# Four reorderings of instructions in an eight-core macaron decoder layer in float32

**Profiler page.** One profiled execution on the slowest core, in us unless ns is written; L12 is line 12 of the kernel. 1 busy time (PEld: TensorE's weight loads), 2 busy tenths in 40 slices (PEclk: granted clock), 3 DMA queues, 4 the chain that ended last, 5 costly groups with the idle time before them and its releaser, 6 DMA issues.

```text
span 922.2 us, 11603 instructions; the slowest of 8 cores (918.3 to 922.2 us)
## 1 busy us (share of the span) xinstructions
PE 906.3 (98%) x4446; PEld 760.3 (82%) x4446; DVE 668.8 (73%) x998; ACT 455.8 (49%) x705; POOL 7.4 (1%) x23
## 2 busy tenths in 40 slices
PE   7999999999999999999999999999999999999996
PEld 6987888888888888888888888888889998758885
DVE  5799767677676767667558877678835876779996
ACT  7744434343434344433444444466633634588773
POOL 0000000000000000000000000000200000000000
PEclk9999999999999999999999999999999999999999
DMA  8122233633331333322898322332402424789970
GB/s 265 57 69 103 101 138 104 204 109 113 121 103 69 125 105 113 103 69 80 301 309 298 114 85 92 124 128 81 148 6 92 173 98 174 240 293 308 340 265 23
DMA packets 28440, 134.69 MB, mean 146 GB/s; under 512 B 2561, under 2 KB 2625, under 8 KB 16866
## 3 DMA queue, kind: packets, MB, share of 16 engines
q1 hardware_dynamic: 27746, 132.45, 42.2%
q10 hardware_dynamic: 288, 0.79, 0.3%
q0 software_dynamic: 352, 0.73, 0.2%
HBM read 113.25 MB, written 20.71 MB: 145 GB/s over the span
## 4 chain that ended last, share of the span: by engine, by line
PE 94%; DVE 3%; DMA 1%; issue 1%; ACT 1%; SPq 0%; DVEq 0%; ACTq 0%
PE ps L1823 89%; PE ps L2047 1%; DMA x_nat<-in_x 1%; DVE w_cols L1155 1%; PE ps L1860 1%; PE ps L2110 1%; PE ps L2161 0%; PE ps L2049 0%; PE ps L2131 0%; DVE minus_max L1631 0%; PE ps L2153 0%; PE ps L2243 0%; PE ps L2112 0%; DVE y_low L1152 0%; DVE pt L1155 0%
## 5 line engine op out<-in xcount | busy, mean ns | idle before, releaser
L1823 PE MATMUL ps<-xc_T,op 128*128 128x512 f32 x960 | 224.4, 389 | 1.0 <-ACT part L684 1.0
L1823 PE MATMUL ps<-xc_B,op 128*128 128x512 f32 (+1 forms) x1008 | 216.8, 371 | 3.2 <-DVE xc_B L1155 3.2
L1823 PEld LDWEIGHTS ps<-xc_T,op 128*128 128x128 f32 x960 | 180.1, 188 | 38.8 <-ACT part L684 1.4
L1823 PE MATMUL ps<-op,op 128*128 128x512 f32 x924 | 209.6, 389 | 0.0
L1823 PEld LDWEIGHTS ps<-xc_B,op 128*128 128x128 f32 x1008 | 177.8, 191 | 35.4 <-DVE xc_B L1155 3.6
L1823 PEld LDWEIGHTS ps<-op,op 128*128 128x128 f32 x924 | 173.4, 188 | 36.0
L684 ACT ACTIVATE op<-raw 128x512 fp32r<-128x512 f32 x205 | 127.1, 624 | 89.3 <-PE ps L1823 86.6
L1155 DVE TENSOR_TENSOR op<-raw,op 128x512 fp32r<-128x512 f32 x205 | 139.4, 686 | 39.6 <-ACT op L684 39.3
L684 ACT ACTIVATE part<-ps 128x512 f32<-128x512 f32 x80 | 47.9, 598 | 123.7 <-PE ps L1823 123.7
L684 ACT ACTIVATE op<-zone 128x512 fp32r<-128x512 f32 x77 | 48.6, 631 | 101.1 <-PE ps L1823 98.8
L1155 DVE TENSOR_TENSOR op<-zone,op 128x512 fp32r<-128x512 f32 x77 | 53.1, 690 | 47.6 <-ACT op L684 47.4
(11 more groups left out here) (204 smaller groups left out, 923.1 us busy)
## 6 DMA issues: line engine op xcount, KB each, us to landing
raw<-in_w_in SPq DMA_DIRECT2D x43, 1024.0 KB, 7.7
raw<-hidden SPq DMA_DIRECT2D x14, 1024.0 KB, 5.0
hidden<-blocks SPq DMA_DIRECT2D x11, 1280.0 KB, 5.6
raw<-in_w_out SPq DMA_DIRECT2D x11, 1024.0 KB, 12.1
zone<-in_w_out SPq DMA_DIRECT2D x8, 1024.0 KB, 12.7
raw<-in_wm_in SPq DMA_DIRECT2D x8, 1024.0 KB, 4.8
hidden<-blocks SPq DMA_DIRECT2D x11, 512.0 KB, 2.8
raw<-hidden SPq DMA_DIRECT2D x7, 768.0 KB, 4.1
```

Source lines behind the costliest of these rows:

```text
L1823: ins = pe.matmul(dst, w_of(a, k), x_of(b, k), start=first and k == ks[0] and (a, b) == PASSES[0], stop=last and k == ks[-1] and (a, b) == ...
```

**Timings so far.**

- time, median of 3 runs: 923.21 us (923.06 to 923.89)
- the profiled execution: 923.96 us
- its span, slowest core (core 3): 922.2 us
- spans of the 8 cores: 918.3 to 922.2 us
- mean granted clock of TensorE: 0.996 to 0.998
- TensorE (PE) busy: 906.3 us, 98%
- VectorE (DVE) busy: 668.8 us, 73%
- ScalarE (ACT) busy: 455.8 us, 49%
- chain that ended last, by engine: PE 94%, DVE 3%, DMA 1%, issue 1%, ACT 1%
- TensorE's longest waits by line: for DVE `xc_B` 3.2 us in 2 times, for ACT `part` 1.0 us once, for DVE `x_own` 0.8 us once, for DVE `w_cols` 0.7 us in 2 times

**Task.**

```python
def _swiglu(h, w_in, w_out):
    gate, up = jnp.split(h @ w_in, 2, axis=-1)
    return (jax.nn.silu(gate) * up) @ w_out

x = x + 0.5 * _swiglu(_rmsnorm(x, norm_ffn1), w_ffn1_in, w_ffn1_out)
x = x + _hybrid_mixer(_rmsnorm(x, norm_mix), w_mix_in, ...)   # attention, pooling, short convolution, @ w_out
x = x + 0.5 * _swiglu(_rmsnorm(x, norm_ffn2), w_ffn2_in, w_ffn2_out)
return _rmsnorm(x, norm_final)
```

**Patch.** Four places. On ScalarE, the square of the third x chunk goes behind the high parts of the first quarter. In step 2, ScalarE copies the partial sum `u2_t` ahead of the first sigmoid. At the end of the mixer, VectorE adds the first half of the output projection to x ahead of the low part of the third weight piece of the second feed-forward, and TensorE does the output projection's last piece of the first half ahead of the third piece of the second half. In the last groups of the second feed-forward, the ninth group's down product is cut in two halves of columns: the first comes a group's columns earlier, the second where the whole one was; and the tenth group's down product comes before the last group's transposes instead of behind them.

```diff
@@ ScalarE @@
             w0_hi(0)
+            x_hi(0)
             first_square(2)
-            x_hi(0)
             w0_hi(1)
@@ ScalarE, step s @@
-                sigmoid(s, 0)
-                part_copy(s, u2_t, 0, 2, 4)
+                if s == PLAIN:
+                    part_copy(s, u2_t, 0, 2, 4)
+                    sigmoid(s, 0)
+                else:
+                    sigmoid(s, 0)
+                    part_copy(s, u2_t, 0, 2, 4)
@@ VectorE @@
             split2_lo(0)
             attended(7)
             split2_lo(1)
-            split2_lo(2)
...
             x2_add(0)
+            split2_lo(2)
             x2_lo(0)
@@ TensorE @@
             output(2, 0)
-            output(2, 1)
             pe.wait_ge(y_ready, HEADS)
             output(3, 0)
+            output(2, 1)
             output(3, 1, (0,))
             turn_x2(0)
@@ TensorE @@
-            def down2(c):
+            def down2(c, pieces=(0, 1)):
                 n = down_pair(c)
-                pe.wait_ge(weights_split, N_FFN2 + n + 1)
-                pe.wait_ge(hid2_split, c + 1)
-                for i, (first, width) in enumerate(LAST if c == GROUPS - 1 else ((0, BANK), (BANK, BANK))):
+                if pieces[0] == 0:
+                    pe.wait_ge(weights_split, N_FFN2 + n + 1)
+                    pe.wait_ge(hid2_split, c + 1)
+                for i in range(len(LAST)) if c == GROUPS - 1 else pieces:
+                    first, width = LAST[i] if c == GROUPS - 1 else (i * BANK, BANK)
...
-                if c < GROUPS - 1:
+                if c < GROUPS - 1 and pieces[-1] == 1:
                     ins.then_inc(down2_ready, 1)
...
                 columns2(c, 1, back2_ready)
                 if 0 < c < GROUPS - 2:
                     down2(c - 1)
-            down2(GROUPS - 3)
+                elif c == GROUPS - 2:
+                    down2(c - 1, (0,))
+            down2(GROUPS - 3, (1,))
+            down2(GROUPS - 2)
             turn2(GROUPS - 1)
-            down2(GROUPS - 2)
             down2(GROUPS - 1)
```

**Forecast.** TensorE, 98% busy with 94% of the chain that ended last, was taken as the bound, so only holes in its list counted. Terms -1.4 - 1.0 - 0.9 + 0.4 = -2.9 us gave 920.4 us, range 919.5 to 921.9.

**Outcome.** About level: a run takes 0.25% less time than it did.

The changed kernel took 920.88 us (median of 7 runs, 920.22 to 921.96) against 923.75 us of the kernel before beside it. The ratio is 0.9975, 95% interval 0.9965 to 0.9984: 2.3 us faster, between 1.5 and 3.2.

The account below looks back on a forecast made before the run.

Parts of the forecast that it names:

- The start: First quarter: high parts written before the third x chunk's square start TensorE about 1.5 us earlier, mostly kept: -1.4 us.
- such a return of the gain: Not-faster case: start's gain lost at the first quarter's second half, and tail hole grown to 2 us: 922.3 us.
- Step 2: TensorE's 0.99 us wait for the partial-sum copy, which stood behind a sigmoid, closes: -1.0 us.
- The x sum: End of the mixer: TensorE's 0.85 us wait for the x sum goes, as projection half and add come earlier: -0.9 us.
- The tail: Last groups: held-back half fills waits of 0.38 and 0.31 us, but a 1.1 us hole opens: net +0.4 us.

**Why the prediction was right in its total and wrong in two of its terms.**

The main cause of the measured gain of 2.3 us is two waits of TensorE that are gone, with a small third part: step 2 became 1.30 us shorter and the handover of the x sum 0.83, each on every one of the eight cores, and the last groups 0.17 on their mean. With these three alone and the start as before the kernel took 0.9976 of its time; the full change took 0.9975.

**The start, forecast at 1.4 us faster: wrong.** This is the step that failed. The prediction took the slowest core of the profile, where ScalarE idled 0.60 us for the third x chunk, and reckoned that writing the first quarter's high parts first would start TensorE 1.5 us earlier. It then kept nearly all of that, because the later quarters were said to hang on TensorE's own transposes, with ScalarE idle before them. With that swap alone the kernel took 1.0002 of its time (0.9993 to 1.0012).

On a core at the full clock the second quarter of products hangs on ScalarE's list, from the parts of the second half of the first weights on. The swap only changes the order of two pieces of work, the square and the high parts, that both stand ahead of these weight parts. ScalarE in the kernel before, on the slowest core (core 3) and on one whose third chunk came as late but whose clock was full (core 7):

```profile
23.87 0.60 ACT L684 ACTIVATE xc_B<-ps 128x512 fp32r<-128x512 f32 x1 [1.16 <-PE ps L1860]
```

```profile
15.59 1.17 ACT L684 ACTIVATE op<-raw 128x512 fp32r<-128x512 f32 x2
...
22.39 2.19 ACT L684 ACTIVATE xc_B<-ps 128x512 fp32r<-128x512 f32 x4
```

and in the changed kernel (core 0):

```profile
15.74 1.16 ACT L684 ACTIVATE op<-raw 128x512 fp32r<-128x512 f32 x2
...
22.51 2.04 ACT L684 ACTIVATE xc_B<-ps 128x512 fp32r<-128x512 f32 x4
```

The idle time of ScalarE ahead of the second quarter's high parts, 1.16 us, stood only on the two cores whose TensorE had run at the low clock (1.15 us on the other); the six others had none before, and none of the eight has any in the changed kernel. There the second quarter of products began 8.73 to 8.75 us after those weight parts had begun on every core. Core 7 before and core 0 after can be laid side by side, as ScalarE took up the first weights at 10.88 and 10.92 us. The first product came at 15.63 and 14.62, 1.0 us earlier; the weight parts came at 15.59 and 15.74, and the second quarter at 24.38 and 24.47. So even on a core with a late chunk nothing of the earlier start was left, unless the clock had fallen. The prediction named such a return of the gain as a way to be wrong, but took only 0.1 us off for it in its sum.

Two more things were missed. First, the wait for the chunk is not on every core: the cores of the same execution began the second quarter between 22.06 and 26.12 us, and on five of eight the third chunk's square had begun by 11 us. There the square used the time in which ScalarE would wait for TensorE to turn the second chunk; put behind the high parts it stands in series, and the mean core came out 0.7 us longer (920.4 against 919.7 us). Second, the slowest core is only picked after the fact: in an execution with the swap alone a core whose first chunk came late began the second quarter at 26.19 us, as late as the slowest had before.

What the swap does give is shelter from the clock. On the two slowest cores of the kernel before, TensorE had idled 2.20 and 1.88 us ahead of its first real product, and its granted clock then was 0.53 to 0.62 for two stretches of 2 us, which is the lower of its levels, 1.2 of 2.4 GHz, for most of them; the first quarter of products took 7.51 us and not 6.01. With the third chunk loaded later in the kernel before, four to six cores lost the clock in every timed execution and the time rose by 0.26%; with dummy products put into the gap as well none did, and the quarter took 6.0 us on all eight. In the changed kernel, with the third chunk loaded later or not, no core lost it. The Trainium skill, "TensorE: Matmul & The Clock Gate", section "What's actually happening", says that the throttled state is the default and that activity releases it; the traces agree, with 0.50 after an idle gap and 1.00 on all cores with the gap filled. A gain of 1.5 us on a core that would have lost the clock and a loss on the others would cancel in the slowest core's time. That fits the mean core's 0.7 us of loss beside 0.3 us on the slowest (921.8 against 921.5); no run takes the two apart.

**Step 2, forecast at 1.0: right in kind, too small.** The copy of the partial sum stood behind a sigmoid that waits for VectorE, and TensorE waited 0.99 us for it. ScalarE before (core 3):

```profile
79.61 0.63 ACT L783 ACTIVATE blocks<-blocks 128x512 f32<-128x512 f32 x1 [3.38 <-DVE blocks L1152]
80.15 0.58 ACT L684 ACTIVATE part<-ps 128x512 f32<-128x512 f32 x1
```

and after (core 0), where the copy waits for TensorE alone and the sigmoid follows at 77.97 us:

```profile
75.46 0.60 ACT L684 ACTIVATE part<-ps 128x512 f32<-128x512 f32 x1 [0.88 <-PE ps L1827]
```

The wait closed, and the stretch became 1.30 us shorter, 0.3 more than the idle time beside the row.

**The x sum, forecast at 0.9: right.** The transposes no longer wait 0.85 us; the stretch from the last row group of the output projection to them went from 7.01 to 6.19 us. Which of the two moves did it, VectorE's addition or TensorE's piece of the projection, no run takes apart.

**The tail, forecast at 0.4 slower: wrong in sign.** The prediction set a new hole of 1.1 us, where the last transposes stand directly before the product that reads them, against two waits for weight columns of 0.38 and 0.31 us that the held-back half would fill. The new hole is as described, 1.02 us beside its row, and from the transposes' start to the product's start 1.40 us pass (907.65 to 909.05) where 0.13 is what a group without a wait takes (900.61 to 900.74): 1.27. But the two waits that went were worth more than the 0.38 and 0.31 beside their rows. In the kernel before (core 3, TensorE's timeline):

```profile
897.13 2.99 PE L1823 MATMUL ps<-w_cols,xg 128*128 128x512 f32 x12
900.50 3.02 PE L1823 MATMUL ps<-w_cols,xg 128*128 128x512 f32 x12 [0.38 <-DVE w_cols L1155]
903.36 0.38 PE L2243 MATMUL ps<-ident,hid 128*128 128x128 f32 x2
...
906.95 2.88 PE L1823 MATMUL ps<-w_rows,hid_t 128*128 128x512 f32 x12
```

and in the changed one (core 0):

```profile
893.69 2.99 PE L1827 MATMUL ps<-w_cols,xg 128*128 128x512 f32 x12
896.52 1.52 PE L1827 MATMUL ps<-w_rows,hid_t 128*128 128x512 f32 x6
897.88 2.89 PE L1827 MATMUL ps<-w_cols,xg 128*128 128x512 f32 x12
900.61 0.38 PE L2247 MATMUL ps<-ident,hid 128*128 128x128 f32 x2
900.74 2.98 PE L1827 MATMUL ps<-w_cols,xg 128*128 128x512 f32 x12
903.56 4.25 PE L1827 MATMUL ps<-w_rows,hid_t 128*128 128x512 f32 x18
907.65 0.38 PE L2247 MATMUL ps<-ident,hid 128*128 128x128 f32 x2
```

Twelve products lie 3.37 us (897.13 to 900.50) from the next start with the wait and 2.83 (893.69 to 896.52) without: 0.54, and the group behind the wait takes 2.86 where one in full flow takes 2.73 (897.88 to 900.61): 0.67 in all for a wait written as 0.38. The second, written 0.31, comes to 0.64 in the same way: from the transposes at 903.36 to the product at 904.05 are 0.69 us, 0.56 more than 0.13, and from there to the next product at 906.95 are 2.90, 0.08 more than the 2.82 (900.74 to 903.56) of a group in the same place after the change. A third, small one is the old place of the last transposes: 906.95 to 909.71 to 909.90 is 2.76 and 0.19 us, 0.09 over 2.73 and 0.13. So 1.40 us went and 1.27 came, and the measured stretch is 0.17 shorter on the mean of the cores. With the old tail put back in the changed kernel it grew by 0.18; over all the profiles the new tail was 0.1 to 0.2 us shorter.

So the total, 920.4 forecast and 920.88 measured, came out near by luck: a term that was 1.4 us too good stood against a step 2 that was 0.3 and a tail that was 0.6 us too bad.

**What to carry to other kernels.**

Before a gain is summed from the slowest core's first microseconds, read the same rows on the other cores: what hangs on a transfer differs by core and by execution, and the slowest one is picked afterwards. A term that repeats to 0.05 us on all eight cores can be added; a wait that exists on three of them cannot. Then ask which engine's list the next stage hangs on: two pieces of work that change places ahead of a third do not bring the third forward, unless the new order fills a wait. And ask what an instruction that "waits" in a list is standing in front of: the square that waited for data on one core was filling a wait on another, so moving it back only traded the one for the other.

**What the runs showed of the hardware.**

A wait between groups of products cost TensorE about 0.3 us more than the idle time beside its row: 1.30 us for 0.99 in step 2, 0.67 for 0.38 and 0.64 for 0.31 in the tail, 1.27 for 1.02 ahead of the last product; ahead of transposes it was 0.83 for 0.85. For the 0.67 the rows show where it lies. In full flow a group starts 0.16 us before the row of the one ahead ends (893.69 + 2.99 = 896.68, next start 896.52), and idle time is counted from that end. The other 0.13 is the group behind the wait, 2.86 us for 2.73. The Trainium skill, "TensorE: Matmul & The Clock Gate", section "Step-by-step: what each phase is for", says that one matmul's drain overlaps the next one's fill and that an isolated one cannot hide it. The direction agrees with the rows above; whether this is the cause of the 0.3 us was not tried.

The length of the gap alone did not decide whether the clock fell. With the third chunk loaded later in the kernel before, cores whose gap ahead of the first real product was 2.19 and 2.30 us kept 1.00, while a gap of 1.88 us in the kernel before was followed by 0.53; with the three other places changed and the start as before, a gap of the same 1.88 us kept 1.00.
